# One 512-column matmul for a high weight tile with both halves of its input, and a shared key turned later

**Profiler page.** One profiled execution on the slowest core, in us unless ns is written; L12 is line 12 of the kernel. 1 busy time (PEld: TensorE's weight loads), 2 busy tenths in 40 slices (PEclk: granted clock), 3 DMA queues, 4 the chain that ended last, 5 costly groups with the idle time before them and its releaser, 6 DMA issues.

```text
span 2077.5 us, 35508 instructions
## 1 busy us (share of the span) xinstructions
PE 2007.5 (97%) x14920; PEld 1790.2 (86%) x14920; DVE 1139.2 (55%) x1987; ACT 888.3 (43%) x1498; POOL 165.5 (8%) x187
## 2 busy tenths in 40 slices
PE   7799999999999999999999999999999999999998
PEld 6759899999789999878688877777777987999998
DVE  6565565667556656524434445444444645666665
ACT  5464543444655445424532334322222435455443
POOL 0030000001203100002510000000000003000000
PEclk9899999999999999989999999999999999999999
DMA  7264589965647575313533324455454431664554
GB/s 222 66 194 155 152 221 218 228 183 161 226 143 190 177 216 170 107 41 121 160 101 98 107 84 142 157 162 174 158 166 143 127 92 30 184 196 146 183 183 132
DMA packets 331613, 317.71 MB, mean 153 GB/s; under 512 B 17061, under 2 KB 315820, under 8 KB 331198
## 3 DMA queue, kind: packets, MB, share of 16 engines
q1 hardware_dynamic: 326580, 301.64, 47.7%
q0 software_dynamic: 3904, 12.03, 3.0%
q10 hardware_dynamic: 970, 1.76, 0.3%
HBM read 306.54 MB, written 8.85 MB: 152 GB/s over the span
## 4 chain that ended last, share of the span: by engine, by line
PE 89%; DVE 5%; ACT 2%; DMA 2%; issue 1%; POOL 0%; ACTq 0%; DVEq 0%; POOLq 0%
PE acc L673 25%; PE acc L674 24%; PE acc L675 24%; DVE w_low L1894 2%; PE pss L838 2%; PE acc L688 1%; PE acc L689 1%; PE acc L690 1%; PE pst L850 1%; PE acc L761 1%; DMA raw<-in_l_w_up 1%; PE acc L821 1%; PE acc L865 1%; PE pso L865 1%; PE acc L789 1%
## 5 line engine op out<-in xcount | busy, mean ns | idle before, releaser
L1894 DVE TENSOR_TENSOR w_low<-raw,w_high 128x1024 fp32r<-128x1024 f32 (+4 forms) x503 | 560.5, 1154 | 174.5 <-ACT w_high L1371 173.7
L1371 ACT ACTIVATE w_high<-raw 128x1024 fp32r<-128x1024 f32 (+4 forms) x503 | 471.5, 984 | 398.7 <-PE acc L675 359.9
L673 PE MATMUL acc<-normed,w_high 128*128 128x256 f32 (+2 forms) x2008 | 636.7, 317 | 3.5 <-DVE w_low L1894 3.3
L674 PE MATMUL acc<-normed,w_high 128*128 128x256 f32 (+2 forms) x2008 | 631.3, 314 | 0.0
L675 PE MATMUL acc<-normed,w_low 128*128 128x256 f32 (+2 forms) x2008 | 630.9, 314 | 0.0
L673 PEld LDWEIGHTS acc<-normed,w_high 128*128 128x128 f32 (+1 forms) x2008 | 384.9, 192 | 32.4 <-DVE w_low L1894 4.4
L675 PEld LDWEIGHTS acc<-normed,w_low 128*128 128x128 f32 (+1 forms) x2008 | 385.0, 192 | 22.7
L674 PEld LDWEIGHTS acc<-normed,w_high 128*128 128x128 f32 (+1 forms) x2008 | 385.2, 192 | 22.1
L673 PE MATMUL acc<-inner,w_high 128*128 128x256 f32 (+2 forms) x1264 | 394.6, 312 | 3.4 <-DVE inner L1907 2.4
L674 PE MATMUL acc<-inner,w_high 128*128 128x256 f32 (+2 forms) x1264 | 391.8, 310 | 0.0
L675 PE MATMUL acc<-inner,w_low 128*128 128x256 f32 (+2 forms) x1264 | 391.2, 310 | 0.0
(11 more groups left out here) (255 smaller groups left out, 2123.2 us busy)
## 6 DMA issues: line engine op xcount, KB each, us to landing
raw<-in_w_ff SPq DMA_DIRECT2D x128, 512.0 KB, 4.4
raw<-in_w_mod SPq DMA_DIRECT2D x96, 512.0 KB, 4.6
raw<-in_w_in SPq DMA_DIRECT2D x84, 512.0 KB, 4.1
raw<-in_l_w_gate SPq DMA_DIRECT2D x44, 512.0 KB, 5.7
raw<-in_l_w_up SPq DMA_DIRECT2D x44, 512.0 KB, 4.7
raw<-in_l_w_down SPq DMA_DIRECT2D x32, 512.0 KB, 4.6
raw<-in_l_w_qkv SPq DMA_DIRECT2D x24, 512.0 KB, 4.4
raw<-in_l_w_out SPq DMA_DIRECT2D x16, 512.0 KB, 4.5
```

Of the source, the lines that this page charges most:

```text
L673: mm(dst, lh, rh, start=i == 0, stop=False)
L674: mm(dst, lh, rl, start=False, stop=False)
L1371: nc.scalar.activation(WH[:, s % NSPLIT, w0:w0 + nw], RAW[:, r:r + nw], ACT.Copy)\
L1894: V.tensor_tensor(WL[:, s % NSPLIT, c], RAW[:, r:r + nw], WH[:, s % NSPLIT, c].bitcast(F32), ALU.subtract).then_inc(w_low, 1)
```

**Starting point.**

- median of 3 runs: 2077.81 us (2075.93 to 2079.65)
- profiled execution: 2079.3 us, span 2077.5 us, granted TensorE clock 0.981
- PE busy: 2007.5 us, 97%, 14920 matmuls
- PEld (weight load) busy: 1790.2 us, 86%
- DVE busy: 1139.2 us, 55%
- ACT busy: 888.3 us, 43%
- L1894, low parts of weights: 503 operations, 560.5 us on DVE
- L2114, gated residual of 128x256: 168 operations of 479 ns on DVE
- PE, PEld busy in 400 to 470 us: 70.00 and 69.47 of 70.00 us (matmuls of 256 columns)
- PE, PEld busy in 1144 to 1154.2 us: 10.20 and 8.45 of 10.20 us (matmuls of 512 columns)
- DMA share in 300 to 400 us: 0.97, 222 GB/s

**Reference program.**

```python
# first block, layer 0 and 1
x = x + mixer(rms_norm(x, g0))                 # attention heads -> o @ w_out
x = x + memory_cross_attention(rms_norm(x, g1), rms_norm(mem, g2), wq, wkv, wo)
x = x + (silu(h @ w_gate) * (h @ w_up)) @ w_down          # hidden width 2816
# mixer of layer 0: sliding-window heads beside MLA heads, whose k_rope is shared by the heads
k_rope = rope(kr[:, :, None, :], positions)[:, :, 0]
# second block, layer 0 and 1 (layer 0 also carries a context of 256 tokens)
mix = merge_branches(pool, sgu, attention, ...)            # ends with y @ w_o
h = h + g1 * mix
h = h + g2 * (square(relu(modulate(norm(h)) @ w_ff1)) @ w_ff2)     # hidden width 4096
```

**Change tried.** Where the product has 256 tokens and its input's high and low part lie in one buffer, the new `side_by_side` multiplies the high weights with both parts in one matmul of 512 columns (an access pattern with two pieces of 256) into a whole bank, and the low weights with the high part into the bank's first half. Every output tile thus has a bank of its own, whose two halves are added when it is emptied. The triple of three 256-column matmuls becomes one of 512 and one of 256. It is used for the mixers' output products, the down products of the first block but for one chunk in layer 1 (in which the context's norm runs), and `w_o`, `ff1` and `ff2` of the second block's last layer. The shared key's rotation is taken out of `rope` and split in two, put behind the maxima of the second and third pair.

```diff
+            def both(high, low):
+                return bass.AP(tensor=high.tensor, offset=high.offset,
+                               ap=[list(high.ap[0]), [low.offset - high.offset, 2], [1, S]])
+            def side_by_side(n, src, kt=KD, ready=None):
+                for i in range(n):
+                    wh, wl = grid(take(kt, 2 * P), kt, 2 * P)
+                    tiles = ([bank(), bank()],) if ready is not None and i == 0 else ([None], [None])
+                    for n_group, group in enumerate(tiles):
+                        if group[0] is None:
+                            group[0] = bank()
+                        for k in range(kt):
+                            if ready is not None and i == 0:
+                                need(ready(k))
+                            high = src.high[:, k, 0:S]
+                            two = both(high, src.low[:, k, 0:S])
+                            for j, b in enumerate(group):
+                                m = j + n_group
+                                c = slice(P * m, P * m + P)
+                                out = b[:].rearrange("p (a n) -> p a n", a=2)
+                                if k == 0:
+                                    mm(out, wh[:, k, c], two, start=True, stop=False)
+                                    mm(b[:, 0:S], wl[:, k, c], high, start=False, stop=False)
+                                else:
+                                    mm(b[:, 0:S], wl[:, k, c], high, start=False, stop=False)
+                                    ins = mm(out, wh[:, k, c], two, start=False, stop=k == kt - 1)
+                                    if k == kt - 1:
+                                        ins.then_inc(acc_full, 1)
+                    used()
...
-                project(3, ot)
+                side_by_side(3, ot)
...
-                            project(4, hidden(c, S), kt=tiles)
+                            side_by_side(4, hidden(c, S), kt=tiles)
...
+                if l:
+                    side_by_side(4, merged(T), ready=lambda k: base + k + 1)
+                else:
+                    project(4, merged(T), T, ready=lambda k: base + k + 1)
...
+                            if l:
+                                side_by_side(1, at_pair, ready=ready)
+                            else:
+                                project(1, at_pair, T, ready=ready)
...
+                            if l:
+                                side_by_side(1, hidden(c, T), kt=tiles)
+                            else:
+                                project(1, hidden(c, T), T, m=cols // P, kt=tiles)
                             if m == 0:
                                 step()
                             if last and m:
-                                turn_out(m - 1, st["acc"] - 2)
+                                turn_out(m - 1, st["acc"] - 3)
```

ScalarE, where ff1 of the last layer is emptied (one copy of 512 columns before), and VectorE after it:

```diff
+                            if l:
+                                for j in range(2):
+                                    b, free = bank()
+                                    nc.scalar.activation(SM[:, st["sig"] % 2, S * j:S * j + S], b[:, S:2 * S],
+                                                         ACT.Copy).then_inc(relu_done, 1)
+                                st["sig"] += 1
+                                highs([hidden(c, T).tiles(m, m + 2)])
...
+                            if l:
+                                i = room()
+                                s = SM[:, st["sig"] % 2, :]
+                                st["sig"] += 1
+                                for j in range(2):
+                                    b, free = bank()
+                                    st["relu"] += 1
+                                    dve.wait_ge(relu_done, st["relu"])
+                                    half = s[:, S * j:S * j + S]
+                                    V.tensor_tensor(half, half, b[:, 0:S], ALU.add).then_inc(free, 1)
+                                    own(free)
+                                V.scalar_tensor_tensor(TMP[:, i % 2, :], s, 0.0, s, ALU.max, ALU.mult)\
+                                    .then_inc(val_done, 1)
```

VectorE, the residuals and the shared key:

```diff
+            def key_turned():
+                b, free = bank()
+                V.tensor_tensor(kr_turned[:, 0, :], b[64:96, 0:S], sin_mla(kr)[:, 0, :], ALU.mult).then_inc(free, 1)
+                st["rot"] += 1
+                own(free)
+            def key_spread():
+                rep = lambda a: bass.AP(tensor=a.tensor, offset=a.offset, ap=[list(a.ap[0]), [0, MLA_H], [1, S]])
+                dve.wait_ge(rot_done, st["rot"])
+                turned(V.tensor_tensor(mk[64:96, :, :], rep(kr), rep(kr_turned[:, 0, :]), ALU.add))
+            def residual_sums(m, gate):
+                for k in m:
+                    b, free = bank()
+                    x = XC[:, k, 0:S]
+                    for j in range(2):
+                        half = b[:, S * j:S * j + S]
+                        if gate is None:
+                            ins = V.tensor_tensor(x, x, half, ALU.add)
+                        else:
+                            ins = V.scalar_tensor_tensor(x, half, MODC[:, gate + k, 0:1], x, ALU.mult, ALU.add)
+                        if j == 0:
+                            link(ins)
+                    ins.then_inc(free, 1)
+                    own(free)
...
-                              lead=lambda: rope(mla_raw, sin_mla, wide=mk[64:96, :, :]))
+                              lead=lambda: rope(mla_raw[0:4], sin_mla),
+                              between=(key_turned, key_spread))
```

More of the change, by code:

```diff
@@ L251, in build @@
         kr = wk(1792, 1, S, p0=64, p1=96)
+        kr_turned = wk(3328, 1, S, p0=64, p1=96)
         cq = wk(2048, 3, S)
@@ L558, in build @@
         gain_in = sem("gain_in")
-        res_done = sem("res_done")
         turned_out = sem("turned_out")
@@ L947, in turn_out @@
                     if u == 3:
-                        pe.wait_ge(res_done, 1)
-                        if k == KD - 1:
-                            copied(g)
+                        copied(g + k - (KD - 1))
                     for t in range(NB):
@@ L1222, in _ @@
                 st["store"] += KD
-                project(4, merged(T), T, ready=lambda k: base + k + 1)
+                if l:
+                    side_by_side(4, merged(T), ready=lambda k: base + k + 1)
+                else:
+                    project(4, merged(T), T, ready=lambda k: base + k + 1)
                 mean_square(sq2 if T == 2 * S else sq1, KD, T)
@@ L1239, in _ @@
                         for m in range(tiles // 2):
-                            project(1, at_pair, T, ready=ready)
+                            if l:
+                                side_by_side(1, at_pair, ready=ready)
+                            else:
+                                project(1, at_pair, T, ready=ready)
                             ready = None
@@ L1252, in _ @@
                         for m in range(D // cols):
-                            project(1, hidden(c, T), T, m=cols // P, kt=tiles)
+                            if l:
+                                side_by_side(1, hidden(c, T), kt=tiles)
+                            else:
+                                project(1, hidden(c, T), T, m=cols // P, kt=tiles)
                             if m == 0:
@@ L1398, in residual_squares @@
                 st["roots"] += 1
-                n = KD * T // BANK
+                n = 8
                 for u in range(units):
@@ L1415, in half_squares, with gained_highs @@
                     nc.scalar.activation(sq_half[s][:, k, :], XC[:, k, S * s:S * s + S], ACT.Square).then_inc(sq_done, 1)
-            def gained_highs(units, gain):
+            def gained_highs(units, gain, n=4):
                 nc.scalar.activation(SCRATCH[:, st["roots"] % 11:st["roots"] % 11 + 1], EPSC[:], ACT.Sqrt)
@@ L1423, in gained_highs @@
                         split()
-                    for i in range(4 * u // units, 4 * (u + 1) // units):
+                    for i in range(n * u // units, n * (u + 1) // units):
                         g = st["acc"] + i
                         act.wait_ge(acc_free[g % 4], g // 4 + 1)
-                        for k in (2 * i, 2 * i + 1):
+                        tiles = range(KD * i // n, KD * (i + 1) // n)
+                        for k in tiles:
                             st["store"] += 1
@@ L1430, in gained_highs @@
                                                  scale=VEC[:, gain + k:gain + k + 1]).then_inc(high_done, 1)
-                        for k in (2 * i, 2 * i + 1):
+                        for k in tiles:
                             nc.scalar.activation(sq1[:, k, :], XC[:, k, 0:S], ACT.Square).then_inc(sq_done, 1)
-                st["acc"] += 4
+                st["acc"] += n
             def root(nt, T, at=0, bias=EPSC):
@@ L1642, in _ @@
                 split()
-                first = st["res"]
-                residual(3)
+                first = 2 * st["res"]
+                residual(6)
```

(55 more changed lines are left out.)

**Forecast.** The prediction took TensorE, busy for 97% of the span, to bound the kernel. It summed 2077.8 - 12.5 (matmuls) - 2.7 (shared key) + 1 (taken back) = 2063 us, range 2056 to 2070.

**Effect.** Change in run time: -0.31%.

The changed kernel takes 2072.92 us (median of 11 runs, 2068.45 to 2076.74) against 2079.37 us of the kernel before in the same runs (2075.03 to 2083.92): a ratio of 0.9969, 95% interval 0.9956 to 0.9981. It is faster by about 6.5 us (4 to 9 by the interval), less than half of the 15 us forecast, and its time lies above the stated range.

The account below looks back on a forecast made before the run.

Parts of the forecast that it names:

- the pace of the matmuls: TensorE's changed triples: one wide and one narrow matmul take 0.347 us if the narrow one waits, against 0.360.
- Why a 256-column matmul is slow: TensorE's 256-column stretches: weight loads are busy throughout, so a matmul takes 0.120 us where its columns need 0.113.
- that term: Matmul gain on TensorE: 960 changed triples at 0.013 us each give 12.5 us.
- that VectorE's additions stay hidden: VectorE: with splits about 4.5 us in a unit of 5.6, so hidden; 1 to 2 us may be taken back.
- strongest way to the other side: Accumulator banks come free too late, 0.5 us lost in each of 60 units: 2093 us; slower given 0.03.
- the key's two operations: First attention: VectorE's 0.42 and 2.28 us, moved behind the second pair's maxima, give about 2.7 us.

**Why the prediction was right in direction and too large in size.**

**What made the kernel faster: the pace of the matmuls.** The change multiplies each tile of high weights with both halves of the input in one matmul of 512 columns, where two of 256 stood, and that joining is the main cause of the gain. The prediction said so. The direct proof is the changed kernel with only the wide matmul split in two again: it took 2082.94 us, 10.8 us more by its ratio (1.0021 against 0.9969 to the kernel before, give or take 3.6). That the gain is 6.5 us and not 10 has its cause in what the same change added on VectorE and ScalarE, below.

**Why a 256-column matmul is slow is only partly shown.** The prediction argued that such matmuls start every 0.120 us although their columns need 0.113, because weight loads are busy throughout. Two rows of the kernel before bear on it: matmuls of only 128 columns, and matmuls of 256 columns whose weights have 96 columns in place of 128 (granted clock 1.00 in both stretches):

```profile
47.54 0.28 PE L674 MATMUL acc<-w_low,normed 128*128 128x128 f32 x1
...
50.22 0.28 PE L674 MATMUL acc<-w_low,normed 128*128 128x128 f32 x1
```
```profile
95.10 0.28 PE L675 MATMUL acc<-inner,w_low 128*96 128x256 f32 x1
...
97.22 0.28 PE L675 MATMUL acc<-inner,w_low 128*96 128x256 f32 x1
```

The former start every 0.112 us (24 in 2.68 us), hardly sooner than the 0.120 of twice the columns, so something other than columns, such as the load, does limit narrow matmuls. The latter start every 0.118 us (18 in 2.12 us), though their load records are shorter, 0.16 us against 0.19. So a shorter load brought back 0.002 us of the 0.007 that the prediction put down to it. Another reading fits its two figures as well: 256 further columns cost 0.107 us (0.227 less 0.120), which leaves a fixed 0.013 us for each matmul of either width. Both readings give 0.347 us for a triple with one matmul less, and the runs don't separate them; what is shown is the price of the second matmul, not what it consists of. Nor does the busy share of the loads decide: a load of 128 columns is recorded with 0.19 us in the 256-column stretch and in the 512-column one alike, so that loads 0.12 us apart fill all of the time whatever sets the distance.

The Trainium skill, "Perfetto Trace Analysis", section "Identifying the Most-Contended Engine", says that the share of time in which matmuls are busy is no good measure of TensorE's distance to its limit, and to use the rate of arithmetic and the weight loads' busy share instead. The trace agrees in so far as matmuls were busy for 97% of the time in both kernels, while loads went from 1790.2 us (86%) to 1734.8 (84%). For the load itself, the Trainium skill, "TensorE: Matmul & The Clock Gate", section "LDWEIGHTS (loading the stationary operand)", gives the weights' columns over 1.2 GHz, an estimate of 107 ns for 128; the nearest row here is the 112 ns between the starts of 128-column matmuls, and the steady 256-column stream started a load every 120 ns.

**The size of that term: 9.9 us and not 12.5.** The prediction put a triple, once the change was made, at 0.347 us (0.227 for the wide matmul and 0.120 for the narrow one). Sixteen triples took 5.60 us, so it is 0.350. The wide matmuls start the next one after 0.23 or 0.24 us, a little later than the 0.227 of a stream of 512-column matmuls. The count of 960 triples was right: the kernel has 960 matmuls fewer. (The prediction's terms add up to 2063.6 us and not 2063, and the kernel before took 2079.4 us where the prediction started from 2077.8; neither explains the gap.)

**The step that failed: that VectorE's additions stay hidden.** The prediction compared 4.5 us of work on VectorE with a unit of 5.6 us, the time in which TensorE works through one weight slot, and allowed 1 us for what might show. The sum was nearly right and the wrong quantity. What has to fit in a unit is the chain from the moment TensorE frees a weight slot to the split of the weights that come into it: copy, addition, square, high part, high split, low split, on two engines that work in order. In ff1, the first product of the second block's last feedforward, this chain was 5.38 us in a unit of 5.76 before; after, it was 5.68 in a unit that should take 5.60. So ff1's units, but for the first, took 5.80 us on average, longer than the 5.77 before the change, and ff1 and ff2 together gained 1.7 of 5.3 us. With VectorE's addition in ff1 cut from 256 to 8 columns they gained 3.6, with the copy and the residual additions cut as well 5.1 us. With ff1 alone put back to three matmuls and its old emptying, they took 0.6 us less than with it changed. Another 1.5 us went in the down product of the first block's layer 1, where four additions of together 1.78 us stand in front of a split, behind a norm; with short additions 0.4 us of the wait was left. Over the whole kernel the new way of emptying costs 5.8 us, give or take 3.4 (1.0021 with it and without wide matmuls, 0.9993 with neither, the shared key late in both). The prediction allowed 1 us for all of it.

The prediction's strongest way to the other side was banks that come free too late, as each needs two dependent additions. The additions did cost time, but the banks were not what TensorE waited for: it was the weights' low parts, split by the engine that also adds. And it cost some 6 us, not 30.

**The shared key: 2.2 us and not 2.7.** The prediction took the whole time of the key's two operations as gain. The wait of 4.4 us ahead of the second pair's scores in the first attention shrank to 1.5, a gain of 2.9 us at that point, close to the forecast; 0.7 us was lost again behind it, where the 2.34 us operation that spreads the key now stands ahead of later work. The move alone was timed at 0.9993, 0.9982 to 1.0004, so by time alone it isn't shown to help.

The sum as read from the traces: 9.9 from the pace, 2.2 from the key, less 3.6 in ff1 and ff2, less 1.5 in layer 1's down product, less 0.3 behind the last matmul, is 6.7 us; timed were 6.5, with an interval of 4 to 9, so that the close match is in part luck. Traces of two of these kernels also differ by shifts of 1 to 3 us that come with the granted clock; the last section has two kinds of them.

**What to carry to other kernels.**

Where TensorE never stands idle and two matmuls in turn use the same weights, joining them to one wide matmul pays, by about 10 ns for a triple of 0.36 us here; read the gain from start to start, not from durations. Before the result is laid out in two halves that another engine has to add, write down the longest chain between freeing a weight slot and having it filled again, and compare that with the unit as it will be after the gain: a chain 0.4 us shorter than the unit is no reserve when the unit shrinks by 0.16 and the chain grows by 0.3. Keep the old form in the stages where it doesn't fit: in ff1 here it was 0.6 us better in the trace.

**What the runs showed of the hardware that was not expected.**

- Waits of up to 0.2 us between matmuls are almost invisible in busy time: in 40 us of ff1 TensorE counts 39.79 us busy, while the units there take about 0.2 us more than their matmuls need. Starts showed it at once.
- The granted clock fell for a moment at one of two places, in some executions at both or at neither, though the code there is the same. Each fall moved the starts behind it by about 1.7 us, a quarter of the effect under study; it struck the kernel before at the second and the changed one at the first place, and so cancelled. Another difference stands near the start: the changed kernel with the key turned early had a mean granted clock of 0.66 between 45 and 60 us where the others had 1.00, with TensorE busy for 14.4 of the 15 us in all of them, and was 2.8 us behind the changed kernel by 75 us. A value between 0.5 and 1 is a mean of stretches at 1.2 GHz and at 2.4 GHz. The windows of the kernel before, then those after (the clock is the number before the last two; after, the fall runs on behind 225 us, where 10 us have 0.88):

```profile
205.00:225.00 20.00, 18.16 (x138) 17.24 (x136) 11.65 (x31) 13.24 (x25) 0.00 (x0) 1.00 0.49 160
605.00:625.00 20.00, 17.14 (x108) 15.16 (x106) 10.65 (x33) 12.25 (x27) 0.00 (x0) 0.91 0.41 132
```
```profile
205.00:225.00 20.00, 17.56 (x125) 16.43 (x124) 11.84 (x34) 13.52 (x28) 0.00 (x0) 0.97 0.46 146
605.00:625.00 20.00, 16.88 (x114) 15.34 (x113) 12.03 (x36) 14.82 (x33) 2.15 (x4) 1.00 0.43 130
```

- Behind a wide matmul whose input comes in two pieces of 256 columns the next one starts after 0.23 to 0.24 us, where 0.227 was needed in a stream of 512-column matmuls. The narrow one in turn takes 0.112 to 0.120. Whether that is the two pieces or the narrow matmul beside it was not separated.
